# Halved first loads, one row of matmuls ahead of a loop, and gate matmuls placed singly in a two-layer float32 kernel

## What was changed

The change has six parts. The first loads of `x` and of the weights come in halves with semaphores of their own, and the first rounding is done by halves too. In `first_blocks` the product with `dg` moves from ahead of the last four groups of pairs to behind two of them. `t_block` in the feed-forward loop and in two iterations of the experts' loop no longer begins with the small bfloat16 matmul; four idle matmuls stand once ahead of the feed-forward loop instead, and one bfloat16 matmul stands behind the loop with the gates. The gate matmuls stand singly behind input blocks 7, 8, 14 and 15. The sums of squares ahead of the first output projection come one weight piece later. Two small pieces of VectorE work are reordered.

```diff
+        GATE_AT = (7, 8, 14, 15)
...
-            x_part(0)
-            first_piece(0)
+            sp.dma_start(hx[:, :, 0:T], x_in[:, :, 0:T]).then_inc(got_first_x, 16)
+            sp.dma_start(raw[:, 0, 0:NCH], stream[0][:, 0:NCH]).then_inc(got_first, 16)
+            sp.dma_start(raw[:, 0, NCH:], stream[0][:, NCH:]).then_inc(loaded[0], 16)
+            sp.dma_start(hx[:, :, T:NCH], x_in[:, :, T:NCH]).then_inc(got_x[0], 16)
...
-                    take_hi(0, 0, True)
+                    act.wait_ge(got_first, 16)
+                    nc.scalar.activation(hi[:, 0, 0:NCH], raw[:, 0, 0:NCH], ACT.Copy)\
+                        .then_inc(first_hi, 1)
+                    act.wait_ge(got_cols, 16)
+                    x_split(n, gain, 0, 1)
+                    act.wait_ge(loaded[0], 16)
+                    nc.scalar.activation(hi[:, 0, NCH:], raw[:, 0, NCH:], ACT.Copy)\
+                        .then_inc(hi_done, 1)
                     act.dma_start(cons_sb[:, P:], cons[:, P:]).then_inc(got_const, 16)
-                    act.wait_ge(got_cols, 16)
-                    x_split(n, gain, 0, 1, 2, 3)
+                    x_split(n, gain, 2, 3)
...
                 second(h)
-                if h == HEADS1 - 1:
-                    mo_lo(0, (6, 7))
                 if h == 2:
                     head_copy(h - 1)
                 head_squares(h - 1)
+                if h == HEADS1 - 1:
+                    mo_lo(0, (6, 7))
...
-                if late:
-                    late()
                 h_chunk(1)
                 x_rest(n + 1, gain, 2, 3)
                 h_chunk(2)
                 x_rest(n + 1, gain, 4, 5)
+                if late:
+                    late()
...
-                    if half and between:
-                        between()
                     rounded(i, k)
...
-                        ins.then_inc((half_used, unit_used)[four], 1)
+                            if j % 4 == 3:
+                                ins.then_inc((half_used, unit_used)[four], 1)
+                            if gate and kb in GATE_AT:
+                                gate(*divmod(GATE_AT.index(kb), HOTS))
...
-                if rows is not None:
-                    pe.wait_ge(got_const, 16)
-                    pe.wait_ge(dg_done, rows + 1)
-                    for tt in range(TT):
-                        ins = plain(ps[:, 4, tt * P:(tt + 1) * P], ones, dg[:, tt, :], True, True)
-                    ins.then_inc(rr_done, 1)
                 for b in range(4):
+                    if rows is not None and b == 2:
+                        pe.wait_ge(got_const, 16)
+                        pe.wait_ge(dg_done, rows + 1)
+                        for tt in range(TT):
+                            ins = plain(ps[:, 4, tt * P:(tt + 1) * P], ones, dg[:, tt, :], True, True)
+                        ins.then_inc(rr_done, 1)
...
+            out1_piece(5, *OUT1[5])
             pe.wait_ge(at_b, HEADS1)
             sums(1)
-            for s in range(5, 16):
+            for s in range(6, 16):
...
-                    t_block(i * 2 + (r0 + s), 0, 2 * s, s == 0)
+                    t_block(i * 2 + (r0 + s), 0, 2 * s)
...
             first_blocks(r0, 1, 1, 30)
+            pe.wait_ge(gate_raw, 1)
+            keep_busy(4, t_bank(0))
             with pe.Fori(1, FB // 2) as i:
                 ffn_blocks(i)
...
             with pe.Fori(1, 3) as i:
-                down_blocks(i)
+                down_blocks(i, None, False)
...
-            def gates_of(i, j, half):
+            def gates_of(i, j, half, n):
...
                 down_blocks(i, gates_of, False)
+            pe.wait_ge(down_summed, 4 * (g0 + GROUPS // 8) - 3)
+            two = i_t[:, 0:P // 2].bitcast(BF16)
+            M.matmul(ps[:, 0, 0:P], two, two, start=True, stop=True)
```

More of the change, by code:

```diff
@@ L192, in build @@
         got_x = [sem(f"got_x{c}") for c in range(4)]
+        got_first_x, got_first, first_hi = sem("got_first_x"), sem("got_first"), sem("first_hi")
         rx_done, dg_done, rr_done, rbc_done = (sem(n) for n in (
@@ L513, in take_lo @@
             def take_lo(i, k, first):
-                pool.wait_ge(hi_done, i * 4 + (k + 1))
+                first_of_all = first and k == 0
+                pool.wait_ge(*((first_hi, 1) if first_of_all else (hi_done, i * 4 + (k + 1))))
                 for half, used in enumerate((half_used, unit_used)):
+                    if first_of_all and half:
+                        pool.wait_ge(hi_done, 1)
                     if not (first and k < 2):
@@ L569, in x_squares @@
                     act.wait_ge(*((h_new, 4 * (n - 1) + c + 1) if n else (got_x[c], 16)))
+                    if (n, c) == (0, 0):
+                        act.wait_ge(got_first_x, 16)
                 for tt in range(TT):
@@ L2158, in rest, with t_block @@
                 return M.matmul(t_bank(b_), w_l, xh[:, i_, :], start=False, stop=last)
-            def t_block(i, k0, bank, short=False, between=None):
+            def t_block(i, k0, bank, short=False, gate=None):
                 if short:
@@ L2185, in turn_for @@
                 else:
-                    turn(n, range(2 if n else 4))
+                    turn(n, range(2))
                 if q == 0 and meanwhile:
@@ L2197, in first_blocks @@
                         pe.wait_ge(free_d, freed)
-                    rounded(i + q // 4, q % 4)
+                    if n or q:
+                        rounded(i + q // 4, q % 4)
+                    else:
+                        pe.wait_ge(first_hi, 1)
                     for j in range(2):
-                        if n and (q, j) == (0, 1):
+                        if n == 0 and (q, j) == (0, 1):
+                            rounded(0, 0)
+                        if (q, j) == (0, 1):
                             turn(n, range(2, 4))
@@ L2287, in turn @@
                 for kb in kbs:
-                    if kb % 4 == 0:
+                    if n == 0 and kb == 0:
+                        pe.wait_ge(got_first_x, 16)
+                    elif n == 0 and kb == 2:
+                        pe.wait_ge(got_x[0], 16)
+                    elif kb % 4 == 0:
                         pe.wait_ge(*((got_x[kb // 4], 16) if n == 0 else
@@ L2710, in down_blocks @@
                     t_block(i * 2 + (r0 + j // 2), 2 * (j % 2), j, short and j == 0,
-                            (lambda j=j: gates_at(i, j, 0)) if gates_at else None)
-                    if gates_at:
-                        gates_at(i, j, 1)
+                            (lambda half, n, j=j: gates_at(i, j, half, n)) if gates_at else None)
             for j in range(4):
@@ L2730, in _ @@
                 down_blocks(i, None, False)
-            def gates_of(i, j, half):
+            def gates_of(i, j, half, n):
                 m = i * 8 + (2 * (j - GATE0) + half)
[L2735 to L2743, removed]
+                if n == 0:
+                    pe.wait_ge(hot_done, m + 1)
+                    pe.wait_ge(hot_i_done, m + 1)
+                    if not isinstance(m, int) or m >= 2:
+                        pe.wait_ge(gated_done, m - 1)
+                ins = plain(ps[:, 4 + half, 2 * n * P:2 * (n + 1) * P], hot_i[:, n, :],
+                            hot_j[:, n].rearrange("p a j -> p (a j)"), True, True)
+                if n == HOTS - 1:
+                    ins.then_inc(gmat_done, 1)
             pe.wait_ge(routed, 1)
```

## The program it belongs to

```python
# first layer
hn = rms_norm(h, g_mix_pre);  u = hn @ w_in
mixed = concat([rms_norm(attn), rms_norm(rec)]) @ w_out
h = h + rms_norm(mixed, g_mix_post)
fn = rms_norm(h, g_ffn_pre)
ff = (silu(fn @ w_ffn_gate) * (fn @ w_ffn_up)) @ w_ffn_down
...
# second layer, experts: idx and gates come from two top-16 searches
u = expert_down[idx]
act = gelu(einsum('tkd,td->tk', u, x))
out = einsum('tk,tkd->td', gates * act, expert_up[idx])
```

## Where the time went without the edit

| | before |
|---|---|
| median of 3 runs | 3201.69 us |
| the profiled execution, its own time | 3197.57 us |
| its span in the trace | 3195.8 us |
| TensorE (PE) busy | 3174.0 us, 99% |
| GpSimd (POOL) busy | 2852.2 us, 89% |
| ScalarE (ACT) busy | 1636.3 us, 51% |
| VectorE (DVE) busy | 1325.5 us, 41% |
| chain that ended last | PE 93%, DVE 4%, POOL 1%, issue 1% |
| granted TensorE clock, mean | 0.999 of full speed |

### Its profile

One profiled execution on the slowest core, in us unless ns is written; L12 is line 12 of the kernel. 1 busy time (PEld: TensorE's weight loads), 2 busy tenths in 40 slices (PEclk: granted clock), 3 DMA queues, 4 the chain that ended last, 5 costly groups with the idle time before them and its releaser, 6 DMA issues.

```text
span 3195.8 us, 52272 instructions
## 1 busy us (share of the span) xinstructions
PE 3174.0 (99%) x16343; PEld 2695.2 (84%) x16343; DVE 1325.5 (41%) x2546; ACT 1636.3 (51%) x2451; POOL 2852.2 (89%) x2172
## 2 busy tenths in 40 slices
PE   9999999999999999999999999999999999999999
PEld 8888888888888888888888888888888888888887
DVE  5468244444300124656523481577882212311111
ACT  5654544444434455435443445677774555555554
POOL 7888899999999997977788889888889999999999
PEclk9999999999999999999999999999999999999999
DMA  6554555555565564545456555555555655655555
GB/s 232 177 166 156 185 185 190 187 188 190 196 199 192 193 203 135 189 158 165 150 177 212 181 180 187 177 172 171 171 171 186 211 192 193 194 193 192 194 191 184
DMA packets 162594, 588.34 MB, mean 184 GB/s; under 512 B 18208, under 2 KB 18848, under 8 KB 161856
## 3 DMA queue, kind: packets, MB, share of 16 engines
q1 hardware_dynamic: 158480, 572.59, 54.6%
q10 hardware_dynamic: 4016, 14.45, 1.3%
HBM read 582.78 MB, written 4.19 MB: 184 GB/s over the span
## 4 chain that ended last, share of the span: by engine, by line
PE 93%; DVE 4%; issue 1%; POOL 1%; ACT 0%; DMA 0%; POOLq 0%; ACTq 0%; DVEq 0%; SPq 0%
PE ps L2154 29%; PE ps L2158 15%; PE ps L2247 8%; PE ps L2240 8%; PE ps L2242 8%; PE ps L2143 7%; PE ps L2145 7%; PE ps L2144 7%; PE ps L2301 4%; POOL lo L520 1%; PE ps L2296 0%; DVE pick L1998 0%; PE ps L2365 0%; DVE gm L1930 0%; DVE pos L1983 0%
## 5 line engine op out<-in xcount | busy, mean ns | idle before, releaser
L520 POOL TENSOR_TENSOR lo<-raw,hi 128x512 fp32r<-128x512 f32 x2168 | 2851.9, 1334 | 335.5 <-ACT hi L549 115.2
L549 ACT ACTIVATE hi<-raw 128x1024 fp32r<-128x1024 f32 x1084 | 1141.2, 1057 | 927.7 <-PE ps L2158 409.1
L2154 PE MATMUL ps<-xx,hi 128*128 128x512 f32 x4288 | 1515.3, 396 | 2.2 <-DVE xx L1166 2.2
L2158 PE MATMUL ps<-xx,lo 128*128 128x256 f32 x4288 | 1201.5, 280 | 1.1 <-POOL lo L520 1.0
L2154 PEld LDWEIGHTS ps<-xx,hi 128*128 128x128 f32 x4288 | 804.5, 188 | 179.7 <-DVE xx L1166 3.8
L2158 PEld LDWEIGHTS ps<-xx,lo 128*128 128x128 f32 x4288 | 810.3, 189 | 2.6 <-POOL lo L520 2.3
L2143 PE MATMUL ps<-hi,hg_h 128*128 128x512 f32 x1024 | 399.0, 390 | 1.0 <-POOL lo L520 1.0
L2145 PE MATMUL ps<-hi,hg_l 128*128 128x512 f32 x1024 | 398.9, 390 | 0.0
L2144 PE MATMUL ps<-lo,hg_h 128*128 128x512 f32 x1024 | 398.8, 389 | 0.0
L2240 PE MATMUL ps<-hi,xx 128*128 128x512 f32 x608 | 241.2, 397 | 1.3 <-ACT hi L549 0.8
L2242 PE MATMUL ps<-hi,xx 128*128 128x512 f32 x608 | 237.0, 390 | 0.0
(11 more groups left out here) (341 smaller groups left out, 2909.8 us busy)
## 6 DMA issues: line engine op xcount, KB each, us to landing
raw<-in_stream SPq DMA_DIRECT2D x1084, 512.0 KB, 3.3
hx<-in_x SPq DMA_DIRECT2D x4, 512.0 KB, 9.1
wg<-in_w_gates ACTq DMA_DIRECT2D x1, 2048.0 KB, 8.7
bias<-in_rpb ACTq DMA_DIRECT2D x1, 2048.0 KB, 8.1
gbc<-in_gains ACTq DMA_DIRECT2D x2, 1024.0 KB, 6.1
spill<-hx ACTq DMA_DIRECT2D x4, 512.0 KB, 3.8
hx_end<-spill ACTq DMA_DIRECT2D x1, 2048.0 KB, 10.6
out<-hx_end SPq DMA_DIRECT2D x7, 256.0 KB, 4.4
```

The costliest lines, as they stand in the source:

```text
L520: nc.gpsimd.tensor_tensor(lo[:, k % 2, n], raw[:, k, n], hi[:, k, n].bitcast(F32), ALU.subtract)\
L549: nc.scalar.activation(hi[:, k, :], raw[:, k, :], ACT.Copy).then_inc(hi_done, 1)
L2154: M.matmul(ps[:, b_, :], w_h, xx[:, i_].rearrange("p a t -> p (a t)"), start=first, stop=False)
L2158: return M.matmul(t_bank(b_), w_l, xh[:, i_, :], start=False, stop=last)
```

## A guess before measuring

The prediction took TensorE, busy for 99% of the span, to bound the kernel, so its waits and matmul pace count. Gains of 1.2 + 1.6 + 1.9 + 2.2 + 3.5 = 10.4 us gave 3191 us, range 3182 to 3200 us.

## Measured

The kernel now needs 0.59% more time.

The change made the kernel slower. Over 13 runs the median is 3218.3 us (3213.64 to 3229.39) against 3199.67 us (3194.87 to 3210.64) before: ratio 1.0059, 95% interval 1.0049 to 1.0069, about 19 us.

The account below looks back on a forecast made before the run.

Parts of the forecast that it names:

- placing the gate matmuls singly: Stage with gates: singly placed gates restore the pairs' faster pace; about 5 us could go, 3.5 us counted.
- the estimate of the pace: Stage with gates: pairs behind two adjacent gates run at about 0.352 us, against the feed-forward loop's 0.347 us; 128 units.
- The way to end slower: Whole kernel: slower feed-forward loop, pace disturbed by single gates, waits only moved; about 3206 us; slower by over 0.5%: chance 0.03.
- the feed-forward loop falling to a slower pace without its small matmul: Feed-forward loop: without its small matmul it drops to 0.352 us a pair, costing 7 to 9 us over 21 x 64 pairs.
- The other terms: Outside the gates: first loads 1.2 us, product with dg 1.6 us, sums of squares 1.9 us, small matmuls 2.2 us.
- The earlier first loads, in halves: Kernel start: half a piece lands and is rounded earlier than the weight load at 7.21 us; 1.2 us gained.
- moved product with dg: In `first_blocks`: behind two more groups its 2.5 us wait gets 1.4 us of cover each time; 1.6 us gained.
- The sums of squares: Ahead of the first output projection: one weight piece of twelve wide matmuls covers their whole wait; 1.9 us gained.
- The 21 small matmuls in the loop: Feed-forward loop: 0.12 us each; the forecast counted 23 removed in all, 2.8 us, or 2.2 us after added matmuls.
- the four idle matmuls ahead of the loop: Ahead of the feed-forward loop: cost about 0.6 us together with the one matmul behind the gates.
- waits that only move to the next load: Part of the slower case: the waits removed merely move to the next load, so their gain is lost; no separate size.

## Review

### Why the prediction was wrong

**The main cause.** I forecast a gain of 10 us, 3.5 us of it from placing the gate matmuls singly, and the kernel lost 19 us. Placing them singly is what lost it: from the first gate matmul to the last, the time went from 388.7 to 409.1 us, 20.4 us more. With the gates alone put back in twos the kernel took 3196.55 us, and the gates 388.7 us again; with the gates alone made single in the kernel before it took 3226.72 us, and the gates 409.2 us. The kernel before took 3205.26 us beside them.

**The mechanism.** Each set of two gate matmuls reads one-hots that VectorE makes in a single buffer, so VectorE can begin the next set only when the last matmul of a set has read them. Behind them VectorE sums and multiplies the set ahead of that one, which frees the bank of the next set; the next set's first matmul waits for all of it. Spreading a set over input blocks 7 and 8, or 14 and 15, ends one set a pair later and starts the next one a pair earlier. Of eight pairs between two sets, which gave 2.62 us from the end of one set to the start of the next, six remain ahead of the set behind block 14, and they cover 1.96 us. The chain on VectorE takes 2.15 us late in the stage; its product grows with the number of finished keys, from 0.41 us at 116 elements to 0.67 us at 220, and the blocks grow from 6.13 to 6.79 us. With that product cut to one key, so that the other keys go without it, and TensorE's program untouched, the waits were gone and the gates took 384.7 us.

**The step that failed.** I summed the gate stage as eight pairs and two gates at TensorE's pace alone, and never laid VectorE's chain from one set to the next beside the pairs that stand between them. As TensorE was busy for 99% of the span, I counted only its waits of before and its pace; VectorE, busy for 41%, did not come in. Whether the estimate of the pace held is not shown: 3.05 us for a unit of eight pairs and two gates should have come down to 3.01 us, worth 3.5 to 5 us, and with the product cut to one key the stage was 4.0 us shorter than before, but the shorter product has an unknown part in that.

**The way to end slower.** I named the single gates as a way to lose 4 us by disturbing the pace. The place was right; the cause was a wait, and it was five times as large. I also named the feed-forward loop falling to a slower pace without its small matmul. The changed kernel's profiled execution did run so, 0.353 us a pair and 474.7 us, but the change did not cause it: in the kernel with the shortened product, whose TensorE program is the same, the loop took 465.8 us.

**The other terms.** All the parts besides the gates I put at 6.9 us. The kernel with only the gates put back had a span of 3194.2 us against 3195.8 us, 1.6 us less, while its median says 0.22% (0.08% to 0.35%); the medians mix the two paces of the loop, so the spans, both with the loop at its fast pace, are the better measure. Four terms were off:

- The earlier first loads, in halves, were put at 1.2 us. The first wide matmul came 1.9 us sooner, but later pieces did not, and together with the moved product with dg 0.65 us was left at the fifth block.
- The sums of squares were put at 1.9 us, the whole of their wait. It went, but 18 us further on a new wait for a rounded weight piece took 0.86 us back. It stands in all four kernels with the later sums, 0.86 to 0.89 us, and in neither of the two without them.
- The 21 small matmuls in the loop cost 0.12 us each, as forecast: 468.3 us with them and 465.8 us without, 2.5 us. But the four idle matmuls ahead of the loop, which replace them, were put at about 0.6 us together with a single one behind the gates. They occupy TensorE from 400.73 to 402.37 us, 1.64 us, behind a wait of 0.33 us:

```profile
400.12 0.28 PE L2175 MATMUL ps<-xx,lo 128*128 128x256 f32 x1
400.73 1.99 PE L2328 MATMUL ps<-cons_sb 128*128 128x256 f32 x8 [0.33 <-DVE ps L1602]
402.37 0.58 PE L2171 MATMUL ps<-xx,hi 128*128 128x512 f32 x1
```

The four calls appear as eight matmuls of 0.2 us each; a rounded matmul of the same 256 columns appears once and takes 0.12 us.

- The two small pieces of VectorE work that were reordered stood in no term. At the start of the second layer they now took 4.4 us directly ahead of what TensorE waited for (2.70 and 1.77 us; before, earlier in the stage, 1.29 and 0.68 us). A wait of 2.46 us became one of 3.66 us, and the clock fell to 0.51 behind it. From its first transposes to its last the stage took 25.68 us before, 27.96 us in the changed kernel and 27.05 us with the gates alone put back. All four kernels with the reordering wait 3.65 or 3.66 us there and the two without it 2.45 or 2.46 us; no run undid the reordering alone. I had named waits that only move to the next load as one way to end slower; this one moved to the next piece of VectorE's work.

The Trainium skill's page "TensorE: Matmul & The Clock Gate" says in its section "Architectural detail: the array is 16× 32×32, not 1× 128×128" that VectorE's queue is strictly first in, first out. The trace agrees: the sums, whose gate matmuls had ended a set earlier, begin only when the one-hots ahead of them in the program are done (2410.49 us, behind one-hots that take 0.88 us from 2409.70 us), so each operation ahead of the product counts.

### What to carry to other kernels

Before moving an instruction that hands a buffer to another engine and takes one back, measure both sides of the loop: the other engine's chain from the hand-over to its answer, and the work that stands between the two on the bounding engine. The least gap counts, not the mean, and a chain that grows through a stage is to be read at the stage's end. An engine at 41% can still be what the bounding engine waits for, round after round.

### What the runs showed of the hardware

The same loop ran at one of two paces. Pairs of a wide and a small matmul in the feed-forward loop, from 500 to 700 us (busy time of TensorE and its count of wide matmuls, weight loads, clock, DMA), in the kernel after, then in the one with the product cut to one key:

```profile
500.00:700.00 200.00, 200.00 (x567) 106.37 (x567) 1.00 0.57 185
```

```profile
500.00:700.00 200.00, 200.00 (x578) 107.88 (x577) 1.00 0.57 189
```

The clock is full in both, and TensorE's program is the same, yet one does 567 pairs and the other 578: 0.353 against 0.347 us a pair, 8.9 us over the loop. With the small matmul in the loop the two were 477.1 and 468.3 us. The 25 runs of the kernel before gather near 3197 and near 3206 us, which this difference would explain; that a single kernel's runs change pace was not shown by two traces of it. What sets the pace stays open.

The Trainium skill's page "TensorE: Matmul & The Clock Gate", section "Back-to-back issue gap", gives N/2.4 + 2.5 ns as the gap of an isolated matmul of N columns at the full clock; by it a pair of 512 and 256 columns would take an estimated 325 ns. The traces show 347 or 353 ns, so the measurement decides.
